# Weight sums of the seven-product pairs formed by GpSimd instead of VectorE

**Profiler page.** How to read it: one execution, slowest core, us unless ns; L and a number is a source line. 1 busy time by engine, 2 the same in 40 slices (tenths; PEclk the granted TensorE clock), 3 DMA queues, 4 the chain that set the end, 5 groups by cost and what they waited for, 6 DMA issues and landing times. The chain is left out here.

```text
span 901.8 us, 12771 instructions
## 1 busy us (share of the span) xinstructions
PE 892.7 (99%) x5219; PEld 776.3 (86%) x5219; DVE 657.0 (73%) x722; ACT 474.9 (53%) x547; POOL 53.8 (6%) x78
## 2 busy tenths in 40 slices
PE   9999999999999999999999999999999999999997
PEld 7988997889998888888888888889987888888886
DVE  5775756745687445576788888887796789877996
ACT  6433544543445333445555555456777765555552
POOL 1010231310010000000000000001000010000000
PEclk9999999999999999999999999999999999999999
DMA  9676345354256665555465556636842476556561
GB/s 318 212 248 219 125 157 169 125 177 139 94 186 199 199 203 193 188 191 203 164 200 189 195 171 207 217 111 193 281 140 94 133 241 187 187 188 205 169 210 47
DMA packets 98574, 163.93 MB, mean 182 GB/s; under 512 B 5271, under 2 KB 37799, under 8 KB 98388
## 3 DMA queue, kind: packets, MB, share of 16 engines
q1 hardware_dynamic: 98516, 163.11, 55.0%
HBM read 162.04 MB, written 3.16 MB: 183 GB/s over the span
## 5 line engine op out<-in xcount | busy, mean ns | idle before, releaser
L1743 DVE TENSOR_TENSOR wlo<-land,whi 128x2048 fp32r<-128x2048 f32 (+2 forms) x142 | 311.9, 2201 | 82.8 <-ACT whi L1289 82.4
L1289 ACT ACTIVATE whi<-land 128x2048 fp32r<-128x2048 f32 (+1 forms) x142 | 261.1, 1843 | 140.1 <-PE acc L675 77.4
L681 PE MATMUL acc<-xT,whi 128*128 128x256 f32 x464 | 134.0, 289 | 0.0
L683 PE MATMUL acc<-xT,whi 128*128 128x256 f32 x464 | 131.2, 283 | 0.0
L685 PE MATMUL acc<-xT,wlo 128*128 128x256 f32 x464 | 131.2, 283 | 0.0
L681 PEld LDWEIGHTS acc<-xT,whi 128*128 128x128 f32 x464 | 88.8, 191 | 3.3 <-issue 2.4
L673 PE MATMUL acc<-whi,xT 128*128 128x512 f32 (+2 forms) x240 | 91.6, 382 | 0.0
L674 PE MATMUL acc<-wlo,xT 128*128 128x512 f32 (+2 forms) x240 | 90.3, 376 | 0.0
L675 PE MATMUL acc<-whi,xT 128*128 128x512 f32 (+2 forms) x240 | 90.1, 375 | 0.0
L683 PEld LDWEIGHTS acc<-xT,whi 128*128 128x128 f32 x464 | 88.9, 192 | 0.3
L685 PEld LDWEIGHTS acc<-xT,wlo 128*128 128x128 f32 x464 | 88.8, 191 | 0.0
(11 more groups left out here) (477 smaller groups left out, 1533.2 us busy)
## 6 DMA issues: line engine op xcount, KB each, us to landing
land<-in_w_in SPq DMA_DIRECT2D x55, 1024.0 KB, 5.1
land<-in_w_up SPq DMA_DIRECT2D x16, 1024.0 KB, 5.2
land<-in_w_ffn_gate SPq DMA_DIRECT2D x22, 512.0 KB, 4.0
land<-in_w_ffn_up SPq DMA_DIRECT2D x22, 512.0 KB, 5.0
land<-in_w_down SPq DMA_DIRECT2D x18, 512.0 KB, 4.6
land<-in_w_in SPq DMA_DIRECT2D x14, 512.0 KB, 4.5
land<-in_w_out SPq DMA_DIRECT2D x6, 1024.0 KB, 5.1
land<-in_w_ffn_down SPq DMA_DIRECT2D x6, 1024.0 KB, 6.0
```

The costliest lines, as they stand in the source:

```text
L681: mm(to, whi[:, s, k, cs], xh[:, k0 + k, :], start=first and c % 2 == 0, stop=False, skip_group_check=True)
L683: mm(to, whi[:, s, k, cs], xl[:, k0 + k, :], start=False, stop=False, skip_group_check=True)
L1289: activate(whi[:, u % PARTS, 0:m, 0:w], land[:, u % LANDS, 0:m, 0:w], ACT.Copy).then_inc(hi_ready, 1)
L1743: v.tensor_tensor(wlo[:, u % PARTS, 0:m, 0:w], land[:, u % LANDS, 0:m, 0:w], whi[:, u % PARTS, 0:m, 0:w].bitcast(F32), ALU.subtract).then_ ...
```

**Starting point.**

- time, median of 3 runs: 903.71 us (903.46 to 903.99)
- the profiled execution: its own time: 903.55 us
- its span: 901.8 us
- TensorE (PE) busy: 892.7 us, 99%
- VectorE (DVE) busy: 657.0 us, 73%
- ScalarE (ACT) busy: 474.9 us, 53%
- GpSimd (POOL) busy: 53.8 us, 6%
- granted TensorE clock: 9 tenths or more in all 40 slices

**Task.**

```python
x = x + jnp.square(jax.nn.relu(h2 @ w_up[l])) @ w_down[l]
...
f = (jax.nn.silu(h @ w_ffn_gate[l]) * (h @ w_ffn_up[l])) @ w_ffn_down[l]
x = x + rms_norm(f, post_ffn_norm[l])
```

**Change tried.** The four sums move from VectorE (three instructions, one of them of two sums) to GpSimd (four instructions). GpSimd starts a pair's sums when its weights have landed and the remainder of the pair before is made. VectorE forms the remainder (`wsum_lo`) as before, and waits for the sums as well. The DMA queue also waits for the sums before it loads over a pair's landing buffer.

```diff
@@ load (SyncE)
             if u >= LANDS:
                 sp.wait_ge(lo_ready, u - LANDS + 1)
+            if u - LANDS in PAIR_AT:
+                sp.wait_ge(wsum_made, PAIR_AT[u - LANDS] + 1)
@@ pair_split (VectorE)
             s = u % LANDS
-            if PAIR_AT[u]:
-                dve.wait_ge(wsum_done, PAIR_AT[u])
             dve.wait_ge(landed[s], land_count(u))
-            link(v.tensor_tensor(wsum[:, 0:2, :], land[:, s, 0, :].unsqueeze(1).to_broadcast([P, 2, NG]),
-                                 land[:, s, 1:4:2, :], ALU.subtract))
-            link(v.tensor_tensor(wsum[:, 2, :], land[:, s, 3, :], wsum[:, 0, :], ALU.subtract))
-            v.tensor_tensor(wsum[:, 3, :], land[:, s, 2, :], wsum[:, 2, :], ALU.subtract).then_inc(wsum_made, 1)
@@ wsum_rest (VectorE)
             dve.wait_ge(wsum_led, i + 1)
+            dve.wait_ge(wsum_made, i + 1)
@@ GpSimd
+        def weight_sums(u):
+
+            s = u % LANDS
+            if PAIR_AT[u]:
+                pool.wait_ge(wsum_done, PAIR_AT[u])
+            if PAIR_AT[u] == 0:
+                pool.wait_ge(asum_done, PAIRS)
+            pool.wait_ge(landed[s], land_count(u))
+            link(g.tensor_tensor(wsum[:, 0, :], land[:, s, 0, :], land[:, s, 1, :], ALU.subtract))
+            link(g.tensor_tensor(wsum[:, 1, :], land[:, s, 0, :], land[:, s, 3, :], ALU.subtract))
+            link(g.tensor_tensor(wsum[:, 2, :], land[:, s, 3, :], wsum[:, 0, :], ALU.subtract))
+            signal(g.tensor_tensor(wsum[:, 3, :], land[:, s, 2, :], wsum[:, 2, :], ALU.subtract), wsum_made)
...
         signal(g.tensor_tensor(up_scale[:, :], rstd[:, 1, :], rstd[:, 1, :], ALU.mult), up_scaled)
+        for u in PAIR_U[:PAIRS]:
+            weight_sums(u)
...
         signal(g.tensor_scalar(dn_scale[:, :], rstd[:, 5, :], D ** -0.5, None, ALU.mult), dn_scaled)
+        for u in PAIR_U[PAIRS:]:
+            weight_sums(u)
```

**Outcome.** The edit cost 3.0% of the run time.

The changed kernel takes 930.65 us (median; 929.50 to 932.01) against 903.71 us (903.46 to 904.46): the ratio is 1.0296, with a 95% interval of 1.0285 to 1.0308. It is 26.9 us slower. The profiled execution shown here took 932.01 us, the longest of the five, with a span of 930.0 us against 901.8 before.

A forecast was written before the change was run, and what follows sets the result against it. TensorE, busy 99% of the span, was taken to bound the kernel; losses of about 12 and 9 us, summed as 20 and taken as 18, gave 921.5 us, range 906 to 932 us.

The forecast's parts named there:

- The forecast's other side: Both down products: VectorE and GpSimd overlap freely, the 9.7 us turn hides behind TensorE, 903.3 us; 0.13 for within 0.2%.
- 20 us, shaded to 18: Both down products together lose 20 us, taken as 18 because part of a GpSimd instruction may overlap VectorE.
- The forecast's two terms, 12 and 9 us: Losses from turns some 3 us too long: about 12 us over the first product's five, 9 us over the second's three.
- First product, forecast 12 us: First down product: five turns of 12.8 to 13.6 us against 10.2 needed, less 2 us of slack, lose about 12 us.
- Second product, forecast 9 us: Second down product: three turns, less 2 us of slack and starting from 9.3 us, lose about 9 us.
- less 2 us: Second down product: 2 us of slack taken off the loss of its three turns, leaving about 9 us.
- The 2 us taken off for a GpSimd instruction that might overlap VectorE's: Both down products: the summed loss of 20 us is taken as 18, as part of a GpSimd instruction may overlap VectorE.

**Why the prediction was right, and which terms were too small.**

**The mechanism held.** The forecast was that moving the sums to GpSimd frees VectorE time that nothing waits for, and lengthens a loop that TensorE does wait for: sums, ScalarE's copy (1.92 us), VectorE's remainder (2.29 us), then the next pair's sums, as there is one buffer. The kernel went from 903.71 to 930.65 us. The main cause is that GpSimd's sums and VectorE's two-operand splits shut each other out: the four sums took 8.7 us in the changed kernel, and a turn 13.1 us where TensorE needed one every 10.2. With VectorE's splits replaced by one-operand instructions of the same length, and all waits kept, the sums took 5.4 us and the kernel 906.24 us, against 904.17 for the kernel before on that chip. So 24.9 of the 27 us hang on the collision, and 2.1 us at most on GpSimd's slower pace.

**The durations held.** GpSimd's 1.3 us for a sum, estimated from one instruction of 256 elements, was measured as 1.28 to 1.30 us when alone; the sums beside VectorE, forecast at 8.5 to 9.3 us, took 8.7; a turn, forecast at 12.8 to 13.6 us, took 13.1 in the first product and 12.9 on average in the second (13.4, 13.1 and 12.1, the last with a unit of two tiles ahead of it).

**The forecast's other side failed as a mechanism.** It was that both engines overlap freely and the loop hides behind TensorE. The undisturbed turn of 9.7 us does fit behind TensorE (9.84 us measured with one-operand splits, and one wait of 1.6 us left), but the engines do not overlap freely in the changed kernel.

**The sum was mis-sized: 20 us, shaded to 18, against 27.** The measured 930.65 us lies within the range of 906 to 932 us, but only just, and 9 us above the point. The forecast's two terms, 12 and 9 us, add up to 21 and not to 20, and they lie low in what its own turn of 12.8 to 13.6 us gives, 11 to 15 and 8.5 to 10.9 us (18 us on 903.7 would also be 921.7 and not 921.5). In the profiled executions, whose spans differ by 28.2 us where the medians differ by 26.9, the parts are these:
- First product, forecast 12 us, measured 14.2. The loop was sized well: five turns of 13.1 instead of 10.2 us are 14.6 us, and the slack, taken as 2 us, was 1.6 (before the change the first remainder was ready 1.0 us ahead of its use, and it started 0.6 us sooner after it). TensorE reached the last pair's sums 13.0 us late. The other 1.3 us had no term in the forecast: behind that wait TensorE worked at half the clock, and the first nine matmuls with that pair's sums took 3.3 us instead of 2.0.
- Second product, forecast 9 us, measured 13.9. The term that failed is the "less 2 us" of slack. Three turns of 12.9 us instead of 9.3 are 10.7 us, and there was no slack to set against them. The first remainder came 1.6 us late instead of early, as GpSimd's sums for the first pair met VectorE in the end of the stage before: four VectorE instructions that the remainder had to wait for were stretched by 4.3 us (0.69 to 1.78 us, 1.75 to 2.85 us and so on), more than the 2.6 us of sums that VectorE was rid of. The forecast saw GpSimd slowed by VectorE, not VectorE by GpSimd. Behind the remainder of the last pair, TensorE at half the clock took 1.7 us more than before for the same matmuls.
- The 2 us taken off for a GpSimd instruction that might overlap VectorE's: little such overlap shows. A blocked sum ended 1.15 us after the split that blocked it, of its 1.29 us alone.

**TensorE's clock, not in the forecast, cost about 3 us by the rows.** TensorE's busy time grew by 7.0 us (892.7 to 899.7), and matmuls behind the longest waits took 0.63 instead of 0.39 us at half clock. Filling the waits with idle matmuls brought the granted clock in the first product from 0.96 to 1.00 and 1.1 of the 1.3 us back in its last pair; the time stayed at 930.00 us (ratio to before 1.0289, against 1.0296 without them, not separated). The loop's last remainder in that product did not move with the clock (593.8 against 594.0 us). While a loop elsewhere sets the pace, slower matmuls use up a wait that would come anyway; those after the last wait of a product count.

**The buffer.** With two buffers for the sums the kernel took 914.10 us, so 17 of the 27 us came from passing the collision on from pair to pair. The collision stays where both engines have work: splits of 2.29 us take up to 3.38, sums of 1.3 us up to 3.22. What the remaining 9.9 us are made of was not separated; GpSimd also waited for weights to land.

**What to carry to other kernels.**

GpSimd is not a free second VectorE: here, while VectorE subtracted two operands in SBUF, a GpSimd subtraction that reads SBUF waited for it (3.22 us instead of 1.29), and the next VectorE subtraction waited for GpSimd in turn (2.85 us instead of 1.75); add the durations of both instead of laying them side by side. Before moving work off a busy engine, ask who waits for that engine: here TensorE waited 0.4 us in all, so nothing could be gained, while the moved work sat in a loop through one buffer that needs 9.8 us of a turn of 10.2 even when nothing collides. And in such a loop look at both ends of the collision, also at the work of the faster engine that is delayed just ahead of the loop's first turn.

**What the runs showed of the hardware that was not expected.**

- With work queued on both engines, the turns are taken one instruction each: in the kernel with two buffers for the sums, two VectorE subtractions of 2.29 us in a row took 3.38 us each, and two GpSimd sums of 1.3 us in a row 3.22 each.
- The length of VectorE's instruction does not decide: a one-operand VectorE instruction with an accumulated sum, 2.28 us long, left GpSimd's sums at 1.3 us, where the two-operand subtraction of 2.28 us stretched one to 3.22. The Trainium skill ("SBUF — State Buffer", section "Who interferes with whom") states that VectorE instructions with at most one input in SBUF, outside the modes that use both ports, do not contend with GpSimd; the trace agrees.
- The granted clock was at half (1.2 GHz) behind a wait of TensorE of 2.6 us: 0.79 and 0.50 in the two windows of 2 us behind it, then 0.85 and 1.00. Yet with the clock kept at full in the first product the kernel took 930.00 instead of 930.65 us, which is not separated from no change.
